# Gated recurrence: both channel halves of the levels' differences on VectorE, where one half was on GpSimd

## The chip, the cores and the metric

The kernel runs on one core of a Trainium2 chip. The metric is the device time of one execution in microseconds (us), the median of several runs. The core has five engines that run their own instruction queues and meet through semaphores: TensorE (PE, with its weight loads as PEld), VectorE (DVE), ScalarE (ACT), GpSimd (POOL) and SyncE (SP, which issues the DMAs here).

## The reference, cut to what matters

The program computes two layers of a decoder for 1024 prompt tokens and 64 sample tokens (8 sequences of 8). One of the three head groups of each layer is a gated linear recurrence with 4 heads of 64 channels, so 256 channels in two halves of 128 partitions:

```
b = cumsum(logf)                                     # per channel, over the tokens of a chunk
att[t, s] = sum_k q[t,k] * exp(b[t,k] - b[s,k]) * k[s,k]   for s <= t
o = att @ v + (q * exp(b)) @ S
S = exp(b_last) * S + (k * exp(b_last - b))^T @ v
```

Then the output of each head is scaled by its root mean square and gated. Everything else of the layer (projection, sparse attention, cross attention, feed-forward) is not touched by the change.

## The kernel before, in words

All of this stands in `mixer_block`, which runs once in each of the two layers. The 1088 tokens lie in nine tiles: eight of 128 prompt tokens and one of 64 sample tokens. In a tile the causal product is split by levels. For a block size m of 64, 32, 16, 8, 4, 2, 1 (`LEVELS`), the queries of the second half of every block of 2m tokens are multiplied with the keys of the first half, both referred to the cumulative sum at the block's middle, so that no exponent is positive. Together with the diagonal (n = 0) that covers every pair of tokens.

Three groups of three tiles (`HG_GROUPS`) with seven levels each give 21 levels L. Each goes through four steps, each on another engine:

1. `diff(eng, ch, L, c)`: two subtractions for the channel half c, lines 816 (keys' side) and 817 (queries' side). Its first act for L > 3 is to wait until TensorE has finished level L - 3, since three buffers `GL[L % 3]` go round. At its end it counts up `s_D[c]`.
2. `level(L)` on ScalarE, line 1120: one Exp over both halves. It waits for both `s_D[0]` and `s_D[1]`.
3. `mult(L)` on GpSimd, lines 1260 and 1261: four multiplications with k and q. At its end line 1263 counts up `s_G`.
4. `heads_att` on TensorE, line 949: for each tile four heads' products into PSUM, in 8 matmul records. It takes turns between two PSUM areas, so a tile waits until the tile before the last one has been kept: `keep_att` on VectorE, line 1353, copies the wanted part out with a mask.

The order is written out by hand. There are 24 slots k (three groups, n = 0 to 7) and six more. In the slot of level L, VectorE does `diff(L + 2, 0)`, then the three `keep_att` of level L; GpSimd does `diff(L + 2, 1)`, then `mult(L + 1)`; ScalarE does the Exp of level L + 1; TensorE does the products of level L. Between them stand, from slot 9 on, the steps that finish a tile: `turn_k` (L963), `tile_out` (L978, L988, L1010), `state` (L1365) and `mean_square` (L1030) with `unit` on VectorE (L1389 to L1394) and a gating product on GpSimd (L1294). Early slots carry single large steps: L1407, L1410 and L1414 on VectorE, the sigmoid of the gates on ScalarE behind slot 7 (L1167, with a table load on either side) and its scaling on GpSimd in slot 8 (L1289), for which it waits.

Of the kernel before, what the change touches and what calls it, by code (L numbers as in the profile page):

```python
# [104 lines left out]
def rows(t):  # L105
    return P if t < NT - 1 else NS
# [177 lines left out]
def chains(e, eng, which):  # L284

    c = Chain(eng, {"dve": e["chd"], "act": e["cha"], "pool": e["chp"]}[which])
    c.n = e["counts"][which]
    return c
# [442 lines left out]
def mixer_block(e):  # L731
# [76 lines left out]
    def diff(eng, ch, L, c):  # L808
        g, n = (L - 1) // 7, (L - 1) % 7 + 1
        m = LEVELS[n - 1]  # L810
        if L > 3:
            eng.wait_ge(s_ap, products_until((L - 4) // 7, (L - 4) % 7 + 1))
        out, b = level_view(L, GL[L % 3], 0)[c], level_view(L, BB, HG_GROUPS[g][0] * P)[c]
        nb = b.shape[1]
        ref = b[:, :, 0, m - 1:m].broadcast_to([P, nb, m])
        ch.mark(eng.tensor_tensor(out[:, :, 0, :], ref, b[:, :, 0, :], ALU.subtract))
        ch.mark(eng.tensor_tensor(out[:, :, 1, :], b[:, :, 1, :], ref, ALU.subtract))
        ch.wait()
        eng.engine_nop().then_inc(s_D[c], 1)
# [11 lines left out]
    with nc.Block() as block:  # L831
# [340 lines left out]
        def _(pool):  # L1172
            ch = chains(e, pool, "pool")
# [57 lines left out]
            for c in range(2):  # L1231
                for part in range(3):
                    a = 512 * part
                    if part < 2:
                        dst, src, n = CB[:, c, a:a + 512], lambda j: UP[:, c, a + j:a + j + 512], 512
                    else:
                        dst, src, n = (CB[:, c, SEQ:TOK].rearrange("p (b s) -> p b s", b=DB),
                                       lambda j: US[:, c, :, j:j + DT], NS)
# [24 lines left out]
                pool.engine_nop().then_inc(s_G, 1)  # L1263

            pool.wait_ge(s_b, 1)
            diff(pool, ch, 1, 1)
            diff(pool, ch, 2, 1)
            mult(1)
            pool.wait_ge(s_fp, 12)
            pool.wait_ge(s_up, 3 * NT)  # L1270
            pool.memset(at("W", 6016, 1536), 0.0).then_inc(s_hz, 1)
            for k in range(len(work)):
                L = nlev(k)
                if L and L + 2 <= 21:
                    diff(pool, ch, L + 2, 1)
                if L and L + 1 <= 21:
                    mult(L + 1)
                if k == len(slots) - 1:
                    pool.wait_ge(s_D[0], 21)
                    pool.wait_ge(s_D[1], 21)  # L1280
                    for h in range(4):
                        pool.tensor_tensor(VB[0:NS, h],
                                           GI[0:NS, NT - 1, h * HD:(h + 1) * HD].unsqueeze(1).broadcast_to([NS, DB, HD]),
                                           e["cs"]("batch")[0:NS].unsqueeze(2).broadcast_to([NS, DB, HD]), ALU.mult
                                           ).then_inc(s_vb, 1)
                if k == 8:
                    pool.wait_ge(s_sg, 2)
                    for c in range(2):
                        ch.mark(pool.tensor_scalar(GG[:, c, :], GG[:, c, :], hgn[:, c:c + 1], None, ALU.mult))  # L1289
                    ch.wait()  # L1290
                for t in todo(k, "norm"):
                    x = YT[:, 2:4, tcol(t)]
                    pool.wait_ge(s_oe, t + 1)
                    pool.tensor_tensor(x, x, GG[:, :, tcol(t)], ALU.mult).then_inc(s_n4, 1)  # L1294
# [3 lines left out]
        def _(dve):  # L1298
            ch = chains(e, dve, "dve")
# [23 lines left out]
                ch.mark(ins)  # L1323
            ch.wait()
            dve.engine_nop().then_inc(s_b, 1)
            diff(dve, ch, 1, 0)
            diff(dve, ch, 2, 0)

            dve.wait_ge(s_up, 3 * NT)
            for c in range(2):  # L1330
# [65 lines left out]
            for k in range(len(work)):  # L1396
                L = nlev(k)
                if L and L + 2 <= 21:
                    diff(dve, ch, L + 2, 0)
                if k < len(slots):  # L1400
                    g, n = slots[k]
                    for t in range(*HG_GROUPS[g]):
                        if t < NT - 1 or n == 0 or LEVELS[n - 1] < DT:
                            keep_att(t, n)
                if k == 1:
                    dve.wait_ge(s_kx, 1)
                    ch(dve.tensor_tensor(KH, KK, KH, ALU.mult))  # L1407
                if k == 2:
                    dve.wait_ge(s_e0, 1)
                    ch(dve.tensor_tensor(QT, GQ, E0, ALU.mult))  # L1410
                    dve.engine_nop().then_inc(s_qs, 1)
                if k == 3:
                    dve.wait_ge(s_cv, 1)
                    ch.mark(dve.tensor_copy(YT[:, 0:2, :], CB))  # L1414
                for t in todo(k, "out"):
                    state(t)
                for t in todo(k, "norm"):
                    dve.wait_ge(s_n2, t + 1)
                    dve.tensor_scalar(VT[t % 2][:, :, 0:rows(t)],
                                      bank(4)[:, 256:512].rearrange("p (c s) -> p c s", c=2)[:, :, 0:rows(t)],  # L1420
                                      1.0 / HD, EPS, ALU.mult, ALU.add).then_inc(s_nv, 1)
                for t in todo(k, "unit"):
                    unit(t)
# [1164 lines left out]
```

## Time and profile before

| what | value |
|---|---|
| median of 3 runs | 4504.32 us (4500.93 to 4510.04) |
| profiled execution | 4521.77 us, span 4519.6 us |
| PE busy | 3930.1 us (87%) |
| DVE busy | 2071.1 us (46%) |
| ACT busy | 982.3 us (22%) |
| POOL busy | 1180.2 us (26%) |

TensorE is the busiest engine over the whole span. The recurrence of the levels takes a small part of it, some 140 us in each layer (from about 557 to 700 us, and again from about 2803 to 2946 us). In the listing of instruction groups, the busy time of a group is a sum over both layers, and "idle before, releaser" tells how long its engine stood still just before those instructions and what ended that. `POOLq L1263` is the semaphore step at the end of `mult`, so a TensorE wait with that name is a wait for a level's multiplications.

### The profile page before, as it was taken

Reading aid. Unit: us, or ns where it says so; the run is one execution under the profiler, and the core shown is the slowest. Engines: PE = TensorE matmul, PEld = TensorE weight load, DVE = VectorE, ACT = ScalarE, POOL = GpSimd, SP = SyncE. Lnnn points to the kernel's source line nnn. Section 1 sums busy time; section 2 is a strip of 40 time slices with the busy share of each in tenths; the row PEclk is TensorE's granted clock in tenths of the full one; section 3 lists DMA queues with packets and bytes.
Section 4 is the critical chain, followed back from the end, with each engine's and each line's share of the span. In section 5 each row is a group of like instructions: output and inputs, shape, how many; then the busy total and the mean of one; then the engine's idle time right before and its main releaser. Section 6 shows DMA issues by size and latency. Waiting matters only on the chain. (4 is left out here: it accounts for less than half of the span.)

```text
span 4519.6 us, 50484 instructions
## 1 busy us (share of the span) xinstructions
PE 3930.1 (87%) x19162; PEld 2702.0 (60%) x19162; DVE 2071.1 (46%) x4141; ACT 982.3 (22%) x1926; POOL 1180.2 (26%) x1043
## 2 busy tenths in 40 slices
PE   5899987769897999999768999877698979999996
PEld 3344564424455889889543445634244668988984
DVE  3699555412043333333637995553130433333336
ACT  2301224410132111112222012344001221211212
POOL 2004661122023122112320156512230221211213
PEclk8899957869997999999878999588799979999998
DMA  3111002252202111111021110023602021111111
GB/s 132 39 40 37 15 1 81 97 185 76 93 19 75 37 37 56 37 37 46 0 70 39 42 44 5 2 80 112 214 31 93 19 75 37 56 37 37 49 35 40
DMA packets 143022, 254.97 MB, mean 56 GB/s; under 512 B 24577, under 2 KB 76162, under 8 KB 142594
## 3 DMA queue, kind: packets, MB, share of 16 engines
q1 hardware_dynamic: 130562, 215.00, 14.0%
q0 software_dynamic: 12288, 37.76, 2.5%
q8 instruction: 98, 1.61, 0.1%
q14 instruction: 74, 0.61, 0.0%
HBM read 231.31 MB, written 21.42 MB: 56 GB/s over the span
## 5 line engine op out<-in xcount | busy, mean ns | idle before, releaser
L2342 PE MATMUL ps<-ffn_parts 128*128 128x512 f32 (+1 forms) x3456 | 809.9, 394 | 20.0 <-DVE arena L2467 20.0
L2332 PE MATMUL ps<-ffn_parts 128*128 128x384 f32 (+1 forms) x4608 | 776.7, 329 | 38.5 <-POOL ffn_parts L2415 38.5
L2332 PEld LDWEIGHTS ps<-ffn_parts 128*128 128x128 f32 x4608 | 773.0, 189 | 43.2 <-POOL ffn_parts L2415 38.9
L2342 PEld LDWEIGHTS ps<-ffn_parts 128*128 128x128 f32 (+1 forms) x3456 | 628.9, 183 | 189.9 <-DVE arena L2467 37.5
L2467 DVE TENSOR_TENSOR arena<-arena,ps 128x1024 f32<-128x1024 f32 (+1 forms) x288 | 351.4, 1220 | 342.2 <-PE ps L2342 338.0
L889 PE MATMUL ps<-arena,arena_rest 128*128 128x512 f32 (+1 forms) x1152 | 379.7, 492 | 3.7 <-PEq L445 2.7
L899 PE MATMUL ps<-arena_rest,arena 128*128 128x512 f32 (+3 forms) x864 | 318.7, 526 | 2.3 <-ACT arena_rest L1072 2.3
L889 PEld LDWEIGHTS ps<-arena,arena_rest 128*128 128x128 f32 x1152 | 191.8, 193 | 193.7 <-issue 192.3
L2420 POOL TENSOR_TENSOR ffn_parts<-arena,ffn_parts 128x1024 fp32r<-128x1024 f32 x64 | 153.5, 2399 | 589.1 <-ACT ffn_parts L2376 589.1
L322 DVE TENSOR_SCALAR_CACHE_REDUCE arena_rest<-arena_rest,small 128x384 bf16<-128x384 f32 (+4 forms) x330 | 278.9, 876 | 2.1
L1924 PE MATMUL ps<-arena_rest,arena 128*128 128x512 f32 (+1 forms) x576 | 255.4, 603 | 21.3 <-DMA arena_rest<-in_w_out 21.3
L2459 DVE TENSOR_TENSOR arena<-arena 128x384 f32<-128x384 f32 (+1 forms) x96 | 73.7, 793 | 387.6 <-ACT arena L2395 387.6
L899 PEld LDWEIGHTS ps<-arena_rest,arena 128*128 128x128 f32 (+1 forms) x864 | 157.7, 185 | 142.4 <-issue 130.9
L1493 POOL DMA_INDIRECT arena_rest<-in_kv,kv_rows x128 | 129.9, 1015 | 408.6 <-ACT arena L1652 278.7
L1853 POOL TENSOR_TENSOR arena<-arena,arena_rest 128x1024 f32<-128x1024 f32 (+1 forms) x36 | 84.5, 2346 | 533.9 <-DVE arena L1845 533.9
L2376 ACT CAST ffn_parts<-arena 128x1024 fp32r<-128x1024 f32 x64 | 67.2, 1050 | 631.8 <-PE ps L2342 618.2
L1924 PEld LDWEIGHTS ps<-arena_rest,arena 128*128 128x128 f32 (+1 forms) x576 | 106.7, 188 | 160.2 <-issue 136.8
L2415 POOL TENSOR_TENSOR ffn_parts<-ffn_raw,ffn_parts 128x512 fp32r<-128x512 f32 x64 | 96.9, 1525 | 310.0 <-ACT ffn_parts L2373 310.0
L318 DVE TENSOR_SCALAR_CACHE_REDUCE arena_rest<-arena_rest,small 128x1088 bf16<-128x1088 f32 (+1 forms) x132 | 168.1, 1311 | 2.3
L949 PE MATMUL ps<-arena_rest 64*128 64x64 f32 (+2 forms) x1088 | 127.6, 405 | 45.6 <-POOLq L1263 23.9
L2415 POOL TENSOR_TENSOR ffn_parts<-arena,ffn_parts 128x512 fp32r<-128x512 f32 x64 | 82.1, 1294 | 307.9 <-ACT ffn_parts L2373 307.9
L2459 DVE TENSOR_TENSOR ffn_raw<-ffn_raw 128x384 f32<-128x384 f32 (+1 forms) x96 | 48.5, 533 | 241.8 <-ACT ffn_raw L2395 241.8
(290 smaller groups left out, 5148.9 us busy)
## 6 DMA issues: line engine op xcount, KB each, us to landing
arena<-in_w_down SPq DMA_DIRECT2D x32, 1024.0 KB, 7.8
arena_rest<-in_kv SPq DMA_DIRECT2D x96, 256.0 KB
arena_rest<-in_w_in SPq DMA_DIRECT2D x10, 2048.0 KB, 8.2
ffn_raw<-in_w_up SPq DMA_DIRECT2D x16, 1024.0 KB, 5.9
arena<-in_w_up SPq DMA_DIRECT2D x16, 1024.0 KB, 5.9
out_y_prompt<-arena SPq DMA_DIRECT2D x3, 4096.0 KB, 11.9
arena<-in_kv SPq DMA_DIRECT2D x32, 256.0 KB
arena<-out_y_prompt SPq DMA_DIRECT2D x2, 4096.0 KB, 24.9
```

What stands on the lines that cost most here:

```text
L318: ch.mark(dve.tensor_scalar(M16[:, moff:moff + w], S[:, off:off + w], thr[:, i:i + 1], None, op, ALU.add, accum_out=cnt[:, i:i + 1]))
L322: ch.mark(dve.tensor_scalar(M16[:, moff:moff + w], S[:, off:off + w], thr[:, i:i + 1], None, op, ALU.add, accum_out=cnt[:, i:i + 1]))
L889: ins = pe.matmul(ps[:, (f % 2) * 1536 + a:(f % 2) * 1536 + b], buf[:, k, c * P:(c + 1) * P], XT[:, k, a:b], start=(k == 0), stop=(k == KC ...
L899: ins = pe.matmul(bank(6 + u % 2, w)[0:R, :], XT[:, k, tcol(t)], buf[:, k, c0:c0 + w], start=(k == 0), stop=(k == KC - 1))
L949: ins = pe.matmul(second(ps[0:R, a:a + R], m), lhs[part, c, cols], second(rhs[part, c, cols], m), start=True, stop=True)
L1493: pool.indirect_dma_start(KV[b % 3][1][:, pg, :], None, i["kv"].rearrange("n p w -> (n p) w"), bass.IndirectOffsetOnAxis(ap=e["kvrow"][:, ...
L1924: ins = pe.matmul(bank(2 * (t % 2) + a)[0:R, :], YT[:, k, tcol(t)], WO[:, k, 512 * a:512 * a + 512], start=(k == 0), stop=(k == KC - 1))
L2332: ins = pe.matmul(bank(3 * c + b, y - x), w[:, k, :], h[:, k, x:y], start=(k == 0 and h is HH and w is WH), stop=(k == KC - 1 and w is WL))
L2342: ins = pe.matmul(bank(b0 + a)[0:R, :], u[:, c, tcol(t)], d[:, c, 512 * a:512 * a + 512], start=(c == 0 and u is UH and d is DH), stop=(c ...
L2415: pool.tensor_tensor(WL[:, ks, :], WU[n][:, ks, c * P:(c + 1) * P], WH[:, ks, :], ALU.subtract).then_inc(s_uh, 1)
L2420: pool.tensor_tensor(DL[:, c, :], WD[:, c, :], DH[:, c, :], ALU.subtract).then_inc(s_dl, 1)
L2467: dve.tensor_tensor(X[0:R, t, :], X[0:R, t, :], ps[0:R, b0:b0 + 1024], ALU.add).then_inc(s_ad, 1)
```

## The change

`diff(L, 1)` moves from GpSimd's program to VectorE's, for all 21 levels. On VectorE it stands directly behind `diff(L, 0)`. Nothing else is changed: the same elements, the same semaphores, the same buffers.

```diff
             pool.wait_ge(s_b, 1)
-            diff(pool, ch, 1, 1)
-            diff(pool, ch, 2, 1)
             mult(1)
...
             for k in range(len(work)):
                 L = nlev(k)
-                if L and L + 2 <= 21:
-                    diff(pool, ch, L + 2, 1)
                 if L and L + 1 <= 21:
                     mult(L + 1)
...
             dve.engine_nop().then_inc(s_b, 1)
-            diff(dve, ch, 1, 0)
-            diff(dve, ch, 2, 0)
+            for n in range(1, 3):
+                for c in range(2):
+                    diff(dve, ch, n, c)
...
                 L = nlev(k)
                 if L and L + 2 <= 21:
                     diff(dve, ch, L + 2, 0)
+                    diff(dve, ch, L + 2, 1)
```

The order of VectorE before, in the slot of level 4 and the start of level 5's (L816 and L817 are the two subtractions, L819 the count, L1353 the three tiles kept):

```order
L816 TENSOR_TENSOR arena_rest<-arena_rest 128x96x2
L817 TENSOR_TENSOR arena_rest<-arena_rest 128x96x2
L819 ISA
L1353 COPY_PREDICATED arena_rest<-msk,ps 128x32x8 x3
L816 TENSOR_TENSOR arena_rest<-arena_rest 128x192
```

And the same place on VectorE in the changed kernel, whose line 1350 is line 1353 of before:

```order
L816 TENSOR_TENSOR arena_rest<-arena_rest 128x96x2
L817 TENSOR_TENSOR arena_rest<-arena_rest 128x96x2
L819 ISA
L816 TENSOR_TENSOR arena_rest<-arena_rest 128x96x2
L817 TENSOR_TENSOR arena_rest<-arena_rest 128x96x2
L819 ISA
L1350 COPY_PREDICATED arena_rest<-msk,ps 128x32x8 x3
```

Two subtractions and a count more now stand ahead of the three tiles that VectorE keeps for TensorE.

On GpSimd, around the scaling of the gates in slot 8 (L1289, L1285 in the changed kernel), with the difference marked:

```order
 L1263 ISA
-L1289 TENSOR_SCALAR arena_rest<-arena_rest,par 128x1088 x2
-L816 TENSOR_TENSOR arena_rest<-arena_rest 128x12x16
-L817 TENSOR_TENSOR arena_rest<-arena_rest 128x12x16
-L819 ISA
+L1285 TENSOR_SCALAR arena_rest<-arena_rest,par 128x1088 x2
 L1260 TENSOR_TENSOR arena_rest<-arena_rest 128x6x32
 L1261 TENSOR_TENSOR arena_rest<-arena_rest 128x6x32
```

The multiplications of level 9 now follow the scaling directly; before, a half of level 10's differences stood between them.

VectorE before in the slot of level 13, where the four instructions of `unit` (L1389 to L1394) lie ahead of the differences:

```order
L1389 TENSOR_TENSOR arena_rest<-arena_rest 128x2x128
L1390 SCALAR_TENSOR_TENSOR arena_rest<-arena_rest 128x2x128
L1391 SCALAR_TENSOR_TENSOR arena_rest<-arena_rest 128x2x128
L1394 TENSOR_TENSOR arena<-arena,arena_rest 128x2x128
L816 TENSOR_TENSOR arena_rest<-arena_rest 128x2x64
L817 TENSOR_TENSOR arena_rest<-arena_rest 128x2x64
L819 ISA
L1353 COPY_PREDICATED arena_rest<-msk,ps 128x128x2 x3
```

The same place in the changed kernel:

```order
L1391 TENSOR_TENSOR arena<-arena,arena_rest 128x2x128
L816 TENSOR_TENSOR arena_rest<-arena_rest 128x2x64
L817 TENSOR_TENSOR arena_rest<-arena_rest 128x2x64
L819 ISA
L816 TENSOR_TENSOR arena_rest<-arena_rest 128x2x64
L817 TENSOR_TENSOR arena_rest<-arena_rest 128x2x64
L819 ISA
L1350 COPY_PREDICATED arena_rest<-msk,ps 128x128x2 x3
```

Here too the three kept tiles move behind one more pair.

## Rows read from the trace of the kernel before

**Rows 1.** Stretches, one per layer: start:end, length, busy by engine, clock, DMA.

```profile
530.00:700.00 170.00, 139.62 (x933) 97.58 (x931) 89.95 (x182) 47.69 (x91) 91.04 (x142) 0.60 0.03 7
2776.00:2947.00 171.00, 139.65 (x933) 97.60 (x931) 90.22 (x184) 47.69 (x91) 91.29 (x142) 0.60 0.03 7
```

**Rows 2.** Waits of TensorE, 530 to 700: us in total, times, longest.

```profile
PE ps L949 <- POOLq L1263: 11.8, 8, 4.5
PE ps L949 <- DVE arena_rest L1353: 9.7, 10, 2.6
```

**Rows 3.** Line 816, both layers: duration ns min/median/max, starts, forms.

```profile
L816 DVE TENSOR_TENSOR arena_rest<-arena_rest x42: 274/360/1227, 532.8 to 2904.3; 128x192 f32<-128x192 f32 x28, 128x128 f32<-128x128 f32 x8, 128x160 f32<-128x160 f32 x6
L816 POOL TENSOR_TENSOR arena_rest<-arena_rest x42: 399/507/2551, 532.9 to 2903.0; 128x192 f32<-128x192 f32 x28, 128x128 f32<-128x128 f32 x8, 128x160 f32<-128x160 f32 x6
```

**Rows 4.** Timeline, levels 5 to 6: start, us, engine, line, [idle before <-releaser].

```profile
579.46 0.51 POOL L816 TENSOR_TENSOR arena_rest<-arena_rest 128x192 f32<-128x192 f32 x1
579.47 2.82 PE L949 MATMUL ps<-arena_rest 64*128 64x64 f32 x24 [0.61 <-POOLq L1263]
579.52 0.66 DVE L817 TENSOR_TENSOR arena_rest<-arena_rest 128x192 f32<-128x192 f32 x1
...
580.65 0.68 POOL L1260 TENSOR_TENSOR arena_rest<-arena_rest 128x192 f32<-128x192 f32 x1
...
583.36 3.08 PE L949 MATMUL ps<-arena_rest 64*128 64x64 f32 x24 [1.06 <-POOLq L1263]
```

**Rows 5.** Timeline, level 4's third tile waiting for a kept tile.

```profile
577.26 0.77 DVE L1353 COPY_PREDICATED arena_rest<-msk,ps 128x256 f32<-128x256 uint8 x2
...
577.75 1.12 PE L949 MATMUL ps<-arena_rest 64*128 64x64 f32 x8 [0.81 <-DVE arena_rest L1353]
...
579.25 0.35 DVE L816 TENSOR_TENSOR arena_rest<-arena_rest 128x192 f32<-128x192 f32 x1
```

**Rows 6.** Timeline, slot of level 10: differences with GpSimd idle.

```profile
606.40 2.83 PE L949 MATMUL ps<-arena_rest 64*128 64x64 f32 x24
...
606.90 0.35 DVE L816 TENSOR_TENSOR arena_rest<-arena_rest 128x192 f32<-128x192 f32 x1
...
607.57 0.44 DVE L1353 COPY_PREDICATED arena_rest<-msk,ps 128x256 f32<-128x256 uint8 x1
```

**Rows 7.** Timeline: VectorE and GpSimd instructions that overlap.

```profile
561.77 2.86 DVE L1407 TENSOR_TENSOR arena_rest<-arena_rest 128x2176 f32<-128x2176 f32 x1
562.30 2.77 POOL L1260 TENSOR_TENSOR arena_rest<-arena_rest 128x192 f32<-128x192 f32 x1
```

**Rows 8.** Timeline, slot of level 13.

```profile
624.82 0.76 DVE L816 TENSOR_TENSOR arena_rest<-arena_rest 128x128 f32<-128x128 f32 x1
...
626.30 1.31 DVE L1353 COPY_PREDICATED arena_rest<-msk,ps 128x256 f32<-128x256 uint8 x2
...
627.08 1.12 PE L949 MATMUL ps<-arena_rest 64*128 64x64 f32 x8 [2.64 <-DVE arena_rest L1353]
```

**Rows 9.** Timeline, from the differences of level 17 to the products of level 16.

```profile
640.24 0.44 POOL L816 TENSOR_TENSOR arena_rest<-arena_rest 128x128 f32<-128x128 f32 x1
...
641.15 0.46 POOL L1260 TENSOR_TENSOR arena_rest<-arena_rest 128x128 f32<-128x128 f32 x1
...
643.34 1.97 PE L949 MATMUL ps<-arena_rest 64*128 64x64 f32 x16 [1.44 <-POOLq L1263]
```

**Rows 10.** Timeline, the chain from level 7's Exp to level 9's products.

```profile
580.71 0.84 ACT L1120 ACTIVATE arena_rest<-arena_rest 128x768 f32<-128x768 f32 x1 [2.55 <-POOLq L819]
...
586.19 0.85 ACT L1120 ACTIVATE arena_rest<-arena_rest 128x768 f32<-128x768 f32 x1
...
590.83 6.06 POOL L1289 TENSOR_SCALAR arena_rest<-arena_rest,par 128x1088 f32<-128x1088 f32 x2
...
598.07 0.59 POOL L1260 TENSOR_TENSOR arena_rest<-arena_rest 128x192 f32<-128x192 f32 x1
...
600.52 2.83 PE L949 MATMUL ps<-arena_rest 64*128 64x64 f32 x24 [2.75 <-POOLq L1263]
```

## The prediction, made before the changed kernel was run

> **What bounds the kernel now.** I read the busy times of the two stretches first, then TensorE's waits in one of them, then the timeline slot by slot. Only the stretches that hold the recurrence matter: line 816 first and last starts inside them in both layers [rows 3], and the two are alike (139.62 and 139.65 us of TensorE, 91.04 and 91.29 us of GpSimd) [rows 1]. So I work out one layer and double it.
>
> No engine fills the stretch: TensorE is busy 140 of 170 us, VectorE 90, GpSimd 91 [rows 1]. The reader should look at who holds TensorE up. It waited 11.8 us in 8 places for a level's multiplications on GpSimd, the longest 4.5, and 9.7 us in 10 places for tiles that VectorE had to keep [rows 2]. The change gives to the first and takes from the second, and the two are nearly equal.
>
> Slot by slot there are three regimes. From level 4 to level 7 GpSimd sets the pace: level 5's products start at 579.47 and level 6's at 583.36, 3.89 us apart, and the last wait to end is GpSimd's both times [rows 4]. Those 3.89 us are the pair of subtractions, 579.46 to 580.65 (1.19 us), and the four multiplications, 580.65 to 583.36 (2.71 us) [rows 4]. Between level 7 and level 9 a chain through ScalarE and GpSimd's scaling of the gates ends at level 9's products, for which TensorE waited 2.75 us [rows 10]. From level 10 on TensorE's own chain of finishing steps sets the pace, and levels follow without a wait, as level 10 does at 606.40 [rows 6], but for a wait on VectorE at level 13 [rows 8] and one on GpSimd at level 16 [rows 9].
>
> **What the change removes.** From GpSimd, 42 pairs, one for each level and layer. One costs 1.19 us in the slot of level 5 [rows 4] and 0.91 us in group three (640.24 to 641.15) [rows 9]. Over the 21 levels that is some 22 us of GpSimd per layer, and nearly all of it is beside other work; what counts is only where TensorE waits for GpSimd.
>
> **What it adds.** To VectorE, 42 pairs and their counts. The pair comes ahead of the three kept tiles, so behind it are queued: the first kept tile of the level, TensorE's third tile (which needs that PSUM area back), and all that TensorE does next. One pair with GpSimd idle takes 606.90 to 607.57, 0.67 us [rows 6]. One pair while GpSimd multiplies takes 624.82 to 626.30, 1.48 us [rows 8]. The trace shows no two pairs in a row on VectorE, so I bound them: 1.3 us with GpSimd idle, 3.0 us under the multiplications. Both rows agree with line 817, which took 0.66 us beside GpSimd's line 816 of 0.51 us [rows 4], where 816 alone takes 0.35 [rows 6].
>
> VectorE's large multiplication L1407 (2.86 us) and GpSimd's L1260 (2.77 us) also ran as if one had stopped the other: L1260 usually takes 0.6 [rows 7, 10]. The Trainium skill says of this, on the page SBUF — State Buffer, section Who interferes with whom, that a VectorE instruction with two SBUF inputs and a GpSimd instruction that reads SBUF take the shared port pair by turns, each for its whole length. L1407 agrees. Behind GpSimd's L1289, two instructions in 6.06 us [rows 10], the rule would hold a subtraction for up to 3.0 us, but the longest of the 42 on VectorE took 1.227 us [rows 3], so "whole length" is not what the trace shows there. Taken literally it would add some 1.5 us per layer in the slot of level 8.
>
> **Levels 1 to 9.** VectorE's own cycle is the two pairs plus what lies from the first kept tile to the next slot's first subtraction, 577.26 to 579.25, 2.0 us [rows 5]. In it TensorE's third tile starts at 577.75 [rows 5]. The slot stays at GpSimd's old 3.89 us while the two pairs take less than 1.9 us; this is the point from which the change turns. Where do they fall? A level's multiplications begin about 1.0 us after its differences are done (Exp of 0.84 us [rows 10] and two handovers) and last 2.5 to 2.7, so they end some 3.6 us after. The next slot's subtractions begin 2.0 us after the same moment. The first 1.6 us are therefore under the multiplications (two subtractions at 0.74), the last two are nearly free (0.33 each): 2.1 us. The slot comes to 4.1 us instead of 3.89: GpSimd's relief of 1.19 us is taken back by VectorE, 0.2 us too much.
>
> Level 7's differences are behind the second pairs in the slots of levels 3, 4 and 5, three times 0.67 us and a little of the port, so 2.3 us later. Level 7's Exp moves from 580.71 to 583.0. Level 8's follows 5.48 us later, with the sigmoid between (586.19 less 580.71) [rows 10], so 588.5 to 589.35. The multiplications of level 8 take 2.45 us (as 598.07 to 600.52 for level 9 [rows 10]), L1289 6.06, the multiplications of level 9 another 2.45, and no pair stands between: 600.3 and, with handovers, 600.4, against 600.52. TensorE on its side arrives later than before (level 8's third tile at about 598, since its differences meet L1289), but the old wait of 2.75 us covers that. Term: -0.1 us. Bounds: if level 7's differences were not late at all, -2.4; if each pair paid 1.48 us and level 8's third tile slipped past the cover, +2.8.
>
> **Levels 10 to 14.** Here no wait for GpSimd is there to be saved. At level 10 the first kept tile started 1.17 us after the products (606.40 to 607.57) [rows 6]; 0.67 later is 1.84, its end 0.49 further (577.26 to 577.75 [rows 5]) is 2.33, while TensorE is ready for its third tile after two tiles, 1.9 us (two thirds of 2.83). So +0.4; the kept tile's end may release a little sooner, and I take +0.3. Levels 11, 12 and 14 are of this kind; at level 11, where `state` is not ahead of the pair, it is less: 0.15, 0.3 and 0.35. Level 13 is the dear one: the third tile already waited 2.64 us for VectorE, whose differences came behind `unit` and under GpSimd's multiplications [rows 8]. The second pair goes wholly to the path: 1.3 us. Sum: 0.3 + 0.15 + 0.3 + 1.3 + 0.35 = +2.4 us. Bounds: +0.7 (one free pair at level 13 only) and +6.7 (five pairs, 1.35 each on the path).
>
> **Levels 15 to 21.** Level 16's multiplications start 0.91 us earlier, as the pair before them goes, and TensorE had waited 1.44 us for them [rows 9]: -0.85, since VectorE's pairs now meet them. Levels of 64 to 8 tokens have only two tiles here, so the kept tile hides. Level 19 has a third: +0.3. Sum: -0.55; bounds -1.4 and +1.
>
> **Sum.** -0.1 + 2.4 - 0.55 = +1.75 us per layer, +3.5 in both. The profiled execution of 4521.77 us (span 4519.6) would be 4525.3; it lies 17.5 us above the median of 4504.32, to which I add the same 3.5: 4508 us. The terms' bounds add to -3.1 and +10.5 per layer, so -6 and +21.
>
> **The clock.** The granted clock averages 0.60 of full speed over the stretch [rows 1]. That costs the levels little: 24 of their matmuls take 2.82 us at 579.47 and 2.83 at 606.40 [rows 4, 6]. But a shift of the stretch's end may move where the clock changes behind it; I leave 2 or 3 us for that on either side.
>
> **The rivals.** *VectorE becomes the bound (slower).* Both pairs of every slot run under the multiplications, 3.0 us, and the slots of levels 4 to 7 take 5.0 us: past the point of 1.9 us. Levels 1 to 9 end +2.8 us and 10 to 14 +6.7: +9.5 per layer, 4523 us. For it speak the 1.48 us at level 13 [rows 8]; against it, GpSimd now multiplies only 2.7 of some 4 us. The skill's rule above leads here too.
>
> *GpSimd's relief comes through (faster).* Of the 11.8 us that TensorE waits for GpSimd, 4.5 belong to L1407 and stay [rows 2]; were the other 7.3 all saved and VectorE's pairs hidden, 14.6 us in both layers, so 4490 us. The waits on VectorE, 9.7 us in 10 places [rows 2], speak against it: VectorE has little room in just these slots. The Trainium skill points this way as well, on the page GPSIMD Engine Reference, section Key points, by which VectorE is about twice as fast in elementwise work; the rows give only 360 against 507 ns for line 816 [rows 3].
>
> *Nothing is decided by it at all.* The pairs hide on both sides and the time is the old one; this falls together with my forecast in what can be measured.
>
> **How the numbers follow.** About 0.2%, 9 us, is what a measurement of this kernel can tell from no change. My forecast lies inside it, and so does the third rival: together 0.56. The slower rival, with the upper part of my own bounds (levels 1 to 14 dearer than taken), 0.30. The faster rival, with the lower part, 0.14. The range from 4494 to 4524 takes in the slow rival and most of the way to the fast one.
>
> **What would show it.** In the changed kernel's profile GpSimd should have no line 816, and VectorE 84 instances of it, with a mean above the old one; TensorE's waits for GpSimd should fall by more than 4 us per layer and those for VectorE rise by more; level 5 to level 6 should take about 4.1 us; level 9 should start within 1 us of where it did; level 13's wait should grow from 2.64 to near 4 us. I am wrong if the two pairs take clearly under 1.9 us at levels 4 to 7 (then it is faster), or 2.9 and more (then slower), or if level 9's start follows VectorE instead of GpSimd.

## The result

The changed kernel took 4521.65 us in the median of 6 runs (4516.09 to 4523.38), the kernel before 4505.81 us in the 6 runs beside it: a ratio of 1.0034, with a 95% interval from 1.0022 to 1.0046. It is slower by 15.8 us, more than the 0.2% that can be told from no change. The forecast was 4508 us; the range up to 4524 held the time, the likeliest case did not happen.

The two profiled executions say nothing of this by their spans. The page of the changed kernel begins:

```profile
span 4519.8 us, 50486 instructions
PE 3924.3 (87%) x19162; PEld 2701.3 (60%) x19162; DVE 2096.7 (46%) x4225; ACT 982.3 (22%) x1926; POOL 1141.8 (25%) x959
```

The span is 4519.8 us, against 4519.6 for the profiled execution of the kernel before, since that one lay some 16 us above its kernel's median and this one (4521.9 us) lies on its own. So what the change did must be read inside a piece of the program that both traces hold. I take the **stretch**: from the first product of a level (the diagonals', line 949, at 556.63 us before and 557.98 after) to the first product of the attention behind it (701.20 and 707.21). It took 144.57 us before and 149.23 after in layer 1, and 144.80 and 149.20 in layer 2: 4.66 and 4.40 us longer, 9.1 in both.

Where it waits, in the two views of the changed kernel that answer to [rows 1, 2]; first the stretches (start:end, length, busy of TensorE, its loads, VectorE, ScalarE, GpSimd, clock, DMA), then TensorE's waits in the first:

```profile
530.00:706.00 176.00, 141.26 (x936) 98.31 (x934) 103.47 (x224) 48.33 (x92) 72.10 (x100) 0.60 0.03 7
2773.00:2949.00 176.00, 140.82 (x935) 98.10 (x933) 103.41 (x226) 47.90 (x92) 72.07 (x100) 0.60 0.03 7
...
PE ps L949 <- DVE arena_rest L1350: 21.9, 19, 3.6
PE ps L949 <- POOLq L1263: 4.0, 2, 3.7
```

The change does what it says: 19 us of GpSimd's work are gone and VectorE has some 13 more. TensorE's waits for GpSimd's multiplications fell from 11.8 to 4.0 us, those for VectorE's kept tiles rose from 9.7 to 21.9. What was won, 7.8 us, is less than what was lost, 12.2, by 4.4 us. The granted clock over these windows is 0.60 as before. In both kernels it falls from 1.00 to 0.50 (from 2.4 to 1.2 GHz) some 7 us into the stretch, in the wait ahead of level 2's products, and is 0.50 to the stretch's end, so it has no part in this.

Line 816 of the changed kernel, to set beside [rows 3]:

```profile
L816 DVE TENSOR_TENSOR arena_rest<-arena_rest x84: 276/354/742, 534.2 to 2907.0; 128x192 f32<-128x192 f32 x56, 128x128 f32<-128x128 f32 x16, 128x160 f32<-128x160 f32 x12
```

There are 84 on VectorE, none on GpSimd, and the median did not rise (354 against 360 ns): about half of them still ran at the 0.35 us that one takes alone.

The slots of levels 5 and 6 in the changed kernel, the same place as [rows 4] (start, us, engine, line, idle before and releaser). Each TensorE row here begins with a third tile, not with a new level: at 581.57 with that of level 4, behind which level 5 starts without a wait at 582.48, and at 585.95 with that of level 5, behind which level 6 starts at 586.86. Both steps are 4.38 us.

```profile
581.57 2.82 PE L949 MATMUL ps<-arena_rest 64*128 64x64 f32 x24 [2.53 <-DVE arena_rest L1350]
582.12 0.68 POOL L1260 TENSOR_TENSOR arena_rest<-arena_rest 128x192 f32<-128x192 f32 x1 [1.95 <-ACT arena_rest L1120]
582.74 0.44 DVE L1350 COPY_PREDICATED arena_rest<-msk,ps 128x256 f32<-128x256 uint8 x1 [0.88 <-PE ps L949]
582.76 0.68 POOL L1261 TENSOR_TENSOR arena_rest<-arena_rest 128x192 f32<-128x192 f32 x1
583.07 0.58 DVE L816 TENSOR_TENSOR arena_rest<-arena_rest 128x192 f32<-128x192 f32 x1
583.39 0.80 POOL L1260 TENSOR_TENSOR arena_rest<-arena_rest 128x192 f32<-128x192 f32 x1
583.58 0.83 DVE L817 TENSOR_TENSOR arena_rest<-arena_rest 128x192 f32<-128x192 f32 x1
584.15 0.79 POOL L1261 TENSOR_TENSOR arena_rest<-arena_rest 128x192 f32<-128x192 f32 x1
584.45 0.70 DVE L816 TENSOR_TENSOR arena_rest<-arena_rest 128x192 f32<-128x192 f32 x1
585.08 0.35 DVE L817 TENSOR_TENSOR arena_rest<-arena_rest 128x192 f32<-128x192 f32 x1
585.47 0.76 DVE L1350 COPY_PREDICATED arena_rest<-msk,ps 128x256 f32<-128x256 uint8 x2
585.57 0.84 ACT L1120 ACTIVATE arena_rest<-arena_rest 128x768 f32<-128x768 f32 x1 [3.53 <-DVEq L819]
585.95 2.83 PE L949 MATMUL ps<-arena_rest 64*128 64x64 f32 x24 [1.55 <-DVE arena_rest L1350]
```

The reader should see three things. GpSimd's multiplications for level 6 are done at 584.94, but TensorE goes on only at 585.95, with level 5's third tile, released by VectorE's kept tile, and so comes to level 6 only at 586.86. The two pairs run from 583.07 to 585.47, 2.40 us, and three of the four subtractions lie under the multiplications (0.58, 0.83, 0.70 us; the fourth, alone, 0.35). And ahead of the pairs VectorE stood idle for 0.88 us, waiting for TensorE's tile (third line): time in which it could have subtracted, had the order let it.

The wait at level 9, the place of the last line of [rows 10]:

```profile
600.42 0.34 DVE L816 TENSOR_TENSOR arena_rest<-arena_rest 128x192 f32<-128x192 f32 x1
...
602.39 0.78 DVE L1350 COPY_PREDICATED arena_rest<-msk,ps 128x256 f32<-128x256 uint8 x2
602.75 0.59 POOL L1261 TENSOR_TENSOR arena_rest<-arena_rest 128x192 f32<-128x192 f32 x1
602.88 1.12 PE L949 MATMUL ps<-arena_rest 64*128 64x64 f32 x8 [1.19 <-DVE arena_rest L1350]
603.93 0.69 PE L963 MATMUL ps<-cst,arena_rest 128*128 128x128 f32 x2
...
604.55 1.76 PE L949 MATMUL ps<-arena_rest 64*128 64x64 f32 x14
```

GpSimd was done at 603.34. TensorE would not have started level 9 then: its third tile of level 8 ran until 604.00, because VectorE had kept the tile before it only from 602.39, behind two pairs; then came a turn, and level 9 at 604.55. Before, TensorE stood ready here for 2.75 us [rows 10].

### The profile page after: what moved, and what is told of

Read it like the earlier page. It is cut to its first block and busy times, and to the rows that moved or that the text cites. A ratio compares the mean times of both kernels' runs of the same rounds, so it can differ in the third digit from the quotient of the medians.

```text
span 4519.8 us, 50486 instructions
## 1 busy us (share of the span) xinstructions
PE 3924.3 (87%) x19162; PEld 2701.3 (60%) x19162; DVE 2096.7 (46%) x4225; ACT 982.3 (22%) x1926; POOL 1141.8 (25%) x959
```

## The experiments

Each kernel was timed in five rounds beside the kernel before, and its stretch read from its own trace. First, all of them in one table: the stretch of layer 1 in two parts, from its start to level 9's first product and from there to the attention (us), and the ratio to the kernel before. In layer 2 the whole stretch is the same within 0.3 us. The median of the kernel before in the same rounds was 4506.5 to 4507.0 us (4505.8 beside the changed kernel, which was timed as told above); the ratio is not exactly that of the medians.

| kernel | to level 9 | from there | stretch | median | ratio, 95% interval |
|---|---|---|---|---|---|
| before | 43.89 | 100.68 | 144.57 | | 1 |
| before itself again | 43.87 | 100.65 | 144.52 | 4509.04 | 1.0005 [0.9996, 1.0014] |
| pad | 43.91 | 100.62 | 144.53 | 4509.55 | 1.0002 [0.9993, 1.0011] |
| changed | 46.57 | 102.66 | 149.23 | 4521.65 | 1.0034 [1.0022, 1.0046] |
| early | 46.52 | 100.66 | 147.18 | 4514.67 | 1.0022 [1.0013, 1.0031] |
| late | 42.79 | 102.68 | 145.47 | 4513.62 | 1.0017 [1.0007, 1.0026] |
| psum | 41.54 | 102.63 | 144.17 | 4512.34 | 1.0011 [1.0002, 1.0020] |
| behind | 45.26 | 97.74 | 143.00 | 4505.72 | 1.0003 [0.9994, 1.0012] |
| around | 43.28 | 98.83 | 142.11 | 4507.26 | 1.0003 [0.9994, 1.0011] |
| split_behind | 44.53 | 98.75 | 143.28 | 4505.31 | 0.9999 [0.9991, 1.0008] |
| merged | 44.28 | 100.88 | 145.16 | 4509.39 | 1.0010 [1.0001, 1.0019] |
| merged_behind | 43.09 | 97.89 | 140.98 | 4503.63 | 0.9991 [0.9982, 1.0000] |
| merged_behind2 | 43.09 | 97.61 | 140.70 | 4503.28 | 0.9991 [0.9982, 0.9999] |
| merged_behind_mult | 43.36 | 97.07 | 140.43 | 4503.02 | 0.9994 [0.9985, 1.0002] |

The theory after the result: VectorE's second pair of a level lies on TensorE's path in two ways. Under the multiplications it is dear (a matter of the port that both share), and it holds up the kept tiles behind it in VectorE's order (a matter of place). Rivals: only the order matters; only the port matters; or the loss comes from elsewhere in the program.

**The kernel before against itself.** No edit.

> The kernel before, unchanged, timed against itself. It shows what a comparison of this kernel can resolve: I expect a ratio within 0.15% of 1. Its profile tells whether the first one of before (4521.77 us, some 16 us above its median) was a chance: I expect an execution nearer to 4506 us, with the recurrence's stretch again 144.6 us from the first diagonal product (556.63 in the first profile) to the first product of the attention behind it (701.2).

It came to 1.0005, with the stretch at 144.52 and 144.73 us. The profiled execution took 4515.1 us, not near 4506 as expected. The stretch repeats to a tenth; the rest of the program does not: the span less both stretches was 4230.2 us in the first trace of this kernel and 4223.8 in this one.

**early and late: half of the change each.** The second half's subtractions are on VectorE for levels 1 to 9 only, or for levels 10 to 21 only.

```
-        eng.engine_nop().then_inc(s_D[c], 1)
+        eng.engine_nop().then_inc(s_D[2 if c and moved(L) else c], 1)
...
-                    diff(dve, ch, L + 2, 1)
+                    if moved(L + 2):
+                        diff(dve, ch, L + 2, 1)
```

> Only the second halves of levels 1 to 9 go to VectorE, the others stay on GpSimd. The theory that VectorE's queue ahead of the kept tiles costs the time, level by level, expects what the two traces show up to level 9's start, 2.7 us later in each layer, so about +5.5 us, unless level 9's wait for GpSimd (the half of level 10's differences stands there again, 1.1 us) adds to it: +5 to +8 us. A rival, that all of it comes from levels 10 to 21, where TensorE's own chain has no slack, expects 0 to +2 us here.

> Only the second halves of levels 10 to 21 go to VectorE. The same theory expects the rest of the difference: levels 10 to 14 lost 2.9 us, level 16 won 1.15, level 20 lost 0.3, so +2.1 us per layer and +4 us in all, and level 8's third tile behind the scaling of the gates may add 1 us per layer. The rival that the late levels carry it all expects +12 to +16 us. If early and late add to about 9 us and not to the 15.8 measured for the whole change, the missing 6 us lie outside the levels (where the clock changes behind the stretch).

The parts add up in the table's columns: early has the whole delay to level 9 (46.52 against 46.57) and none behind it, late has all of that behind it (102.68 against 102.66). And late is 1.1 us faster to level 9 than the kernel before, although it moves only pairs of level 10 and above: that of level 10, which took the time between GpSimd's 6 us of scaling (over at 596.89) and level 9's multiplications (598.07) [rows 10], no longer stands there. So GpSimd's relief is real; in the changed kernel the delay of the pairs before it covers it. Both halves lose: early 2.6 us a layer up to level 9, late 2.0 behind it (0.9 over its whole stretch). The times lie above what I had expected, +9.9 us for early (5 to 8 expected) and +7.7 for late (4 expected): each carries a surplus of its own outside the stretch, 4.7 and 6.2 us, which comes up again under pad.

**psum: the port.** In levels 3 to 9 the differences take their reference from a piece of PSUM bank 7 instead of SBUF, and add, so the differences are not the reference's; count, place and order of the instructions stay.

```
+        if 3 <= L <= 9:
+            ref = bank(7)[:, P:P + nb * m].rearrange("p (n m) -> p n m", m=m)
+            ch.mark(eng.tensor_tensor(out[:, :, 0, :], ref, b[:, :, 0, :], ALU.add))
+            ch.mark(eng.tensor_tensor(out[:, :, 1, :], b[:, :, 1, :], ref, ALU.add))
```

> The changed kernel, but in the differences of levels 3 to 9 the reference operand comes from a PSUM bank that nothing writes then, with an addition in place of the subtraction, so each of these instructions has one SBUF input instead of two; the values of the recurrence are other ones. Same number and size of instructions. The theory that the port shared with GpSimd makes the pairs dear (2.4 to 3 us for two under the multiplications) expects two pairs in 1.3 to 1.4 us, 3.3 to 3.5 us from level to level at levels 4 to 7 instead of 4.4 to 5.0, level 9 about 3 to 5 us earlier in its stretch than in the changed kernel, and a time 6 to 10 us below it. The rival that the count of instructions on VectorE alone is the cost expects the pairs and the time to stay within 2 us of the changed kernel's.

The slot of level 5 of this kernel (its TensorE rows begin with third tiles too):

```profile
579.82 2.82 PE L956 MATMUL ps<-arena_rest 64*128 64x64 f32 x24 [1.72 <-DVE arena_rest L1357]
...
581.64 0.68 POOL L1267 TENSOR_TENSOR arena_rest<-arena_rest 128x192 f32<-128x192 f32 x1
581.98 0.35 DVE L818 TENSOR_TENSOR arena_rest<-ps,arena_rest 128x192 f32<-128x192 f32 x1
582.25 0.35 DVE L819 TENSOR_TENSOR arena_rest<-arena_rest,ps 128x192 f32<-128x192 f32 x1
582.28 0.68 POOL L1268 TENSOR_TENSOR arena_rest<-arena_rest 128x192 f32<-128x192 f32 x1
...
583.13 2.83 PE L956 MATMUL ps<-arena_rest 64*128 64x64 f32 x24 [0.48 <-DVE arena_rest L1357]
```

With one input from PSUM a subtraction takes 0.35 us under the multiplications, and these take 0.68 instead of 0.80. Two pairs are 1.31 us (581.33 to 582.64) instead of 2.40, the slot 3.31 instead of 4.38, and level 9 starts 5.0 us earlier than in the changed kernel, 2.3 earlier than before. The port is shown as a cause. The Trainium skill (SBUF — State Buffer, Who interferes with whom) says that a VectorE instruction with at most one SBUF input, outside the modes that use both of its ports, does not contend with GpSimd; this trace agrees (0.35 and 0.68 us). The rival "only the order" falls for levels 1 to 9.

**behind, around, split_behind: the place.** behind has both pairs behind the first kept tile of the level, around the first pair ahead of it and the second behind it. split_behind is the kernel before, a pair on each engine, with VectorE's behind the kept tile. The edit of around, against the changed kernel:

```
                     diff(dve, ch, L + 2, 0)
-                    diff(dve, ch, L + 2, 1)
...
                             keep_att(t, n)
+                        if t == HG_GROUPS[g][0] and L and L + 2 <= 21:
+                            diff(dve, ch, L + 2, 1)
```

> The changed kernel with both halves of the differences behind the first kept tile of the slot instead of ahead of all three. Same instructions on each engine. The theory that the cost is what stands ahead of the kept tile that TensorE's third tile waits for expects that wait to go: levels 10 to 12 and 14 as in the kernel before, level 13 even 1.5 us better than before, levels 4 to 7 some 3.6 us apart, and the stretch from the first diagonal product to the attention at 141 to 143 us (before 144.6, changed 149.2), so 12 to 16 us below the changed kernel. The rival that VectorE simply has too much to do in the slots (pairs under the port and kept tiles, whatever the order) expects levels 4 to 7 at 4.3 us or more and a stretch of 147 us or more.

> The changed kernel, all subtractions on VectorE, the first half's ahead of the first kept tile and the second half's behind it. If what costs is only that the kept tile is behind a second pair, it takes away what levels 10 to 14 lost (2.85 us per layer), but leaves two pairs in each cycle of VectorE, so levels 1 to 9 keep most of their +2.7: stretch 145 to 146 us, ratio 1.001. Rival (the length of the cycle alone decides): stretch as changed, 149.2 us, ratio 1.003. If it reaches the 143.0 us of the kernel with both pairs behind the kept tile, half of the move is enough.

> The kernel before with its split between the engines kept (one channel half on each), and only VectorE's half moved behind the first kept tile of the level. It asks whether the place of the subtractions matters with no second pair in it. Place theory: at levels 4 to 7 GpSimd keeps the slot at about 3.9 us as before, while from level 10 on the first kept tile comes a pair earlier, so the wait of level 13 (2.64 us) shrinks by about 1.3 us and those of levels 10, 12 and 14 by a few tenths: stretch of a layer from 144.6 to about 142.7 us, time -3.5 us, ratio 0.999. Rival (a late subtraction delays the level after next, so nothing is gained): stretch 144 to 145 us, ratio 1.000.

From level 9 on, all three come to 97.7 to 98.8 us, 1.9 to 2.9 us less than the kernel before and 3.8 to 4.9 less than the changed one. There the cost was the place. For the wait at level 13, whose like before is in [rows 8], the changed kernel has the first line below and behind has the second:

```profile
633.56 1.12 PE L949 MATMUL ps<-arena_rest 64*128 64x64 f32 x8 [3.33 <-DVE arena_rest L1350]
```

```profile
628.55 1.12 PE L949 MATMUL ps<-arena_rest 64*128 64x64 f32 x8 [0.97 <-DVE arena_rest L1350]
```

Up to level 9 I had expected around to keep most of the delay, since VectorE still has two pairs in each of its cycles. It did not: 43.28 us, less than the kernel before. Its slot of level 5:

```profile
579.21 2.82 PE L949 MATMUL ps<-arena_rest 64*128 64x64 f32 x24 [0.37 <-DVE arena_rest L1350]
579.30 0.35 DVE L816 TENSOR_TENSOR arena_rest<-arena_rest 128x192 f32<-128x192 f32 x1
579.57 0.35 DVE L817 TENSOR_TENSOR arena_rest<-arena_rest 128x192 f32<-128x192 f32 x1
...
580.36 0.43 DVE L1350 COPY_PREDICATED arena_rest<-msk,ps 128x256 f32<-128x256 uint8 x1 [0.44 <-PE ps L949]
...
582.72 3.08 PE L949 MATMUL ps<-arena_rest 64*128 64x64 f32 x24 [0.69 <-POOLq L1263]
```

One pair now runs at 579.30 to 579.92, alone and in the time in which VectorE waits for TensorE's tile in any case; that wait is 0.44 instead of 0.88 us. The slot is 3.51 us instead of 4.38, and what releases level 6's products is GpSimd again. A VectorE cycle is thus not "the pairs plus 2.0 us": part of the 2.0 is a wait that can take a pair. With both pairs there (behind) one of the two is out in the open again, and level 9 is at 45.26. For these levels I had expected 3.6 us a slot of behind; they were 4.4 to 4.8 us, VectorE's again, as the rival said, while its whole stretch of 143.0 was as the theory said.

split_behind moved where I had said from level 9 on, but gave 0.6 us back before it; the time, 0.9999, can't be told from the kernel before.

**merged and merged_behind: one pair for both halves.** The four subtractions of a level are two, over 384 elements each; at the old place (merged) or behind the first kept tile.

```
-        out, b = level_view(L, GL[L % 3], 0)[c], level_view(L, BB, HG_GROUPS[g][0] * P)[c]
-        nb = b.shape[1]
+        out, b = both_view(L, GL[L % 3], 0), both_view(L, BB, HG_GROUPS[g][0] * P)
+        nb = b.shape[2]
```

> The changed kernel with one subtraction over both channel halves instead of two (two instructions per level on VectorE instead of four, one count instead of two), at the changed kernel's place. The same elements. If the price of a pair is mostly its number of instructions and turns at the port, both halves together take 1.0 to 1.7 us instead of 1.3 to 2.9, levels 4 to 7 come at 3.2 to 3.7 us and the stretch ends near 143 us; if it is the elements, the slots stay near 4.4 us and the stretch above 147 us.

> Both together: one subtraction over both halves, behind the first kept tile. By the first theory GpSimd's multiplications (2.5 to 2.7 us) and TensorE's products (2.8 us) are then what is left: levels 4 to 7 about 3.1 us apart, the stretch 139 to 141 us, some 8 us below the kernel before in both layers, if nothing outside the stretch takes it back. The rival, that a change of VectorE's program costs some 5 us outside the stretch in the timed runs (all four altered kernels so far lie 5 to 6 us above what their stretches explain), expects only 3 us below the kernel before.

> The merged subtractions behind the first kept tile once more, unchanged, because its ratio of 0.9991 [0.9982, 1.0000] could not be told from 1. If its trace (stretch 141.0 us against 144.6, 3.6 us in each layer) is what counts, -4 to -7 us and a ratio of 0.9985 to 0.9992; if it is no gain, 1.000.

Merging is worth 4.1 us a layer to the changed kernel (149.23 to 145.16), place and merging together 8.3 (140.98). One over 384 elements took 0.55 us alone and up to 1.04 beside GpSimd, and in the slots of levels 4 to 6 a merged pair took 1.6 to 2.0 us where two separate pairs took 2.1 to 2.4. That is less than I had expected: merged's slots of levels 5 and 6 were 3.7 and 4.0 us and its stretch 145.2, not near 143, and merged_behind's levels 4 to 7 were 3.7 to 4.6 us apart, not 3.1. merged_behind is faster than the kernel before in both timings, 0.9991 and 0.9991, some 4 us. The intervals end at 1.0000 and 0.9999, so the times alone leave a doubt; but its stretches are 3.6 to 3.9 us shorter in all four layers of two traces, and the stretch repeats to 0.3 us.

**merged_behind_mult: GpSimd's multiplications merged as well.**

```
-                for c in range(2):
-                    ch.mark(pool.tensor_tensor(out[c][:, :, 0, :], out[c][:, :, 0, :], kk[c][:, :, 0, :], ALU.mult))
-                    ch.mark(pool.tensor_tensor(out[c][:, :, 1, :], out[c][:, :, 1, :], q[c][:, :, 1, :], ALU.mult))
+                for a, f in ((0, kk), (1, q)):
+                    ch.mark(pool.tensor_tensor(out[:, :, :, a, :], out[:, :, :, a, :], f[:, :, :, a, :], ALU.mult))
```

> All subtractions on VectorE, one instruction over both channel halves, behind the first kept tile, and now GpSimd's multiplications too as one instruction over both halves (two per level instead of four). Theory: GpSimd's fixed cost of two instructions per level goes from the path where TensorE waits for it (levels 3 to 9 and 16): 0.1 to 0.3 us a level, stretch from 141.0 to 139.5 us, ratio 0.998. Rival (the length goes by elements, and a longer GpSimd instruction holds VectorE longer): stretch 141 us or more, ratio 0.999 or above.

The stretch fell by 0.3 to 0.6 us, about a third of what I had expected, and the time did not change measurably (0.9994 against 0.9991). A merged multiplication took 0.99 us alone, where two separate ones took 0.59 each, so GpSimd's instructions go mostly by their elements. And the rival's second half came true: the longest subtraction of the levels took 1.52 us in this kernel (from 583.21, beside a multiplication of 1.55) and 1.04 in merged_behind.

**pad: the rest of the loss.** Twice the longer stretch is 9.1 us, the measured loss 15.8. By their ratios all kernels with moved subtractions lie 3.3 to 6.5 us above what their stretches say; the kernel before run again, pad and split_behind 1.0 to 2.4. This surplus is not firm: each ratio is known to about 4 us, by the medians the two kinds overlap (merged 1.5, behind 2.2 against 1.7 to 2.7), and in the traces the span less both stretches is 4218.0 to 4223.6 us in the ten of the first kind and 4211.5 to 4230.3 in the four others, whose mean is only 1.5 us lower. pad is the kernel before with 63 more instructions without effect a layer on VectorE, issued while it waits ahead of the recurrence: had the mere count of VectorE's instructions been the cause, it would show.

```
+            dve.wait_ge(s_kk, 1)
+            for _ in range(63):
+                dve.engine_nop()
```

> The kernel before with 63 empty instructions per layer more on VectorE, in the 24 us in which it waits for the logarithm anyway (63 is what the change added to its program). The stretch stays at 144.6 us. Whoever holds that a longer VectorE program costs 5 to 6 us outside the stretch expects +5 us; whoever takes the surplus for scatter of the comparison expects 0 within 4 us.

It is 1.0002 with the old stretch; the 5 us that the count would cost lie at the upper end of its interval (1.0011), so the count is very likely not it. The traces show one place: the attention right behind the stretch, from the products of line 1528 to those of line 1567. In the eight layers of the four kernels whose subtractions are still split (before, the same again, pad, split_behind) it took 148.1 to 151.5 us, mean 149.5, five of them under 148.7; in the twenty layers of the other ten traces 149.2 to 151.1, mean 150.7. The two kinds overlap here too: in the first trace of the kernel before it took 151.4 us in both layers, longer than the changed kernel's 150.0 and 151.0. At its start the gathers of the page table begin 0.3 us earlier after the memset in all kernels of the second kind. The kernel before, run again, and the changed kernel:

```profile
2944.45 0.52 POOL L1488 MEMSET arena_rest<- 128x512 f32 x1 [8.38 <-POOLq L831]
2945.53 1.10 POOL L1493 DMA_INDIRECT arena_rest<-in_kv,kv_rows  x1 [0.56 <-issue]
...
2965.50 0.37 ACT L1648 COPY arena_rest<-ps 128x256 f32<-128x256 f32 x1 [10.32 <-remote]
```

```profile
2949.72 0.53 POOL L1486 MEMSET arena_rest<- 128x512 f32 x1 [8.39 <-POOLq L831]
2950.51 1.11 POOL L1491 DMA_INDIRECT arena_rest<-in_kv,kv_rows  x1 [0.27 <-issue]
...
2973.24 0.37 ACT L1646 COPY arena_rest<-ps 128x256 f32<-128x256 f32 x1 [11.56 <-remote]
```

Then ScalarE stands for 10 to 12 us (the last line of each), and in the same time VectorE (6.1 us at a time in the former, 7.5 in the latter) and TensorE (9.1 and 10.5), while the 16 gathers and other loads fill the DMA engines (a share of 1.00 from 2956 to 2966 us in the former); the length of that stop varies by some us from layer to layer. Of the 6.7 us, 2.3 would be of this place by the means. Why the gathers start earlier, whether that lengthens the stop, and what the three engines wait for there, no run has shown; the DMA records of that time hold four or five packets of the instruction queues among the others, and whether the engines waited for those was not tested. The remaining 4.4 us are within the interval of the ratio (0.12% is 5.4 us). So the 9.1 us in the stretches are explained, and the rest of the 15.8 stays open.

## Why the prediction was wrong in its likeliest case

**What bounds the kernel** held: TensorE goes from waiting on GpSimd to waiting on VectorE, as the waits above show, and so did the point of 1.9 us from which the change turns: a slot was the two pairs and 2.0 us both in the changed kernel (2.40 and 4.38) and in psum (1.31 and 3.31). The forecast was that the two nearly cancel; they don't.

**Levels 1 to 9** is the term that failed: -0.1 us taken, +2.68 measured (43.89 to 46.57), just under its upper bound of +2.8. Two steps of it were wrong.

- The pairs' length was put at 2.1 us, the slot at 4.1. The pairs took 2.40 us at levels 5 and 6 (2.0 to 2.7 in the slots of levels 2 to 8), the slots 4.38 and 4.67. I had let two of four subtractions fall under the multiplications; it was three, since both sides get longer: the multiplications beside them take 0.80 instead of 0.68 and so reach further. Level 7's Exp came 3.5 us late, not 2.3 (24.08 to 27.59 us from the stretch's start).
- Level 9's wait was taken to be ended by GpSimd, with 2.75 us of cover for TensorE's own lateness. That lateness exceeded the cover (level 8's third tile started 39.40 us into the stretch before and 44.90 in the changed kernel, 5.5 us later), and level 9 followed VectorE. GpSimd's own chain was late as well: it was done 45.36 us into the stretch, when level 9 had started at 43.89 before. This was named as one of the signs that would make the forecast wrong, and the price as the bound; I gave it too little weight.

**Levels 10 to 14** were nearly right: +2.4 taken, +2.85 measured. By levels, from the start of one's products to the next: +0.61, +0.55, +0.61, +0.70, +0.39, against 0.3, 0.15, 0.3, 1.3, 0.35. Level 13 was overpriced (its wait grew from 2.64 to 3.33 us, not to near 4: two pairs took 2.36 us there, 630.42 to 632.78, where one had taken 1.48), levels 10 to 12 underpriced: at these levels the second pair, 0.66 us with GpSimd idle, lies almost whole on the path.

**Levels 15 to 21**: -0.55 taken; measured -1.15 at level 16 and +0.30 at level 19's third tile, -0.85 in sum.

**The sum** was +1.75 us a layer and came out at +4.66, 2.9 more, of which the first term has 2.8. Outside the stretch I had nothing but 2 or 3 us for the clock; there the loss was larger, some 6.7 us, which stays open for the most part. That the range held the time owes something to luck: its bounds were added up from terms of the stretch, and the stretches account for only 9.1 us of the 15.8. **The slower rival**, at 4523 us, lies near the measured time, but not by its working: its slots of 5.0 us and its +6.7 for levels 10 to 14 did not come; it had +9.5 us a layer where 4.66 were measured, and the rest of the program filled the gap. **The faster rival** is right in its first half, as late and around show: where VectorE has room, GpSimd's relief comes through.

**Smaller readings.** The prediction sets 2.82 us at 579.47 beside 2.83 at 606.40 to say that the clock costs the levels little, but the clock was 0.50 at both. In the kernel before, eight of these matmuls took 0.66 us at a granted clock of 1.00 (first line) and 1.12 us at 0.50 (second):

```profile
559.73 0.66 PE L949 MATMUL ps<-arena_rest 64*128 64x64 f32 x8 [0.18 <-DVE arena_rest L1353]
```

```profile
573.27 1.12 PE L949 MATMUL ps<-arena_rest 64*128 64x64 f32 x8 [1.98 <-DVE arena_rest L1353]
```

Both kernels pay that alike, so the forecast does not hang on it. The prediction also expected the mean of line 816 on VectorE to rise; it fell, from 492 to 425 ns. And its doubt that a subtraction is held for the whole length of GpSimd's scaling was right, while beside the multiplications it is held to their end, as the last section shows.

## What to carry to other kernels

Moving work from an engine that is waited for to one whose results are also waited for moves the wait; before counting the relief, list what stands behind the new place in that engine's order, and look there for a stop that the work could fill (here 0.88 us per slot: one pair put in it turned the stretch's loss of 4.7 us a layer into a gain of 2.5, though the whole time, 1.0003, only came back to the old one). When an engine takes over the second half of a piece of work, issue both halves as one instruction. And size the profiled stretch against itself, not the whole span: the executions of the kernel before ran from 4498 to 4522 us, while its stretch repeated within 0.3.

## What the runs showed of the hardware

- A VectorE subtraction over 192 elements with both inputs in SBUF took 0.35 us alone and mostly 0.58 to 0.84 beside GpSimd's multiplications, which went from 0.68 to 0.80; with one input in PSUM it took 0.35 beside them and left them at 0.68. In the slot of level 5 shown above the two take turns of a whole multiplication: the three lengthened subtractions end at 583.65, 584.41 and 585.15, each 0.21 or 0.22 us after the multiplication that was running when it began (583.44, 584.19 and 584.94). One of GpSimd's small multiplications again stretches beside VectorE's large one, as in [rows 7], and ends 0.45 us after it:

```profile
563.79 2.74 DVE L1405 TENSOR_TENSOR arena_rest<-arena_rest 128x2176 f32<-128x2176 f32 x1
564.22 2.76 POOL L1261 TENSOR_TENSOR arena_rest<-arena_rest 128x192 f32<-128x192 f32 x1
```

- GpSimd's scaling (two instructions of 3.03 us each) did not hold VectorE so. In late the second of them ran from 593.93 to 596.96, and of the four subtractions inside it the first took 1.21 us and the other three 0.35 each:

```profile
590.91 6.05 POOL L1295 TENSOR_SCALAR arena_rest<-arena_rest,par 128x1088 f32<-128x1088 f32 x2
...
594.10 1.21 DVE L819 TENSOR_TENSOR arena_rest<-arena_rest 128x192 f32<-128x192 f32 x1
595.23 0.35 DVE L820 TENSOR_TENSOR arena_rest<-arena_rest 128x192 f32<-128x192 f32 x1
595.62 0.35 DVE L819 TENSOR_TENSOR arena_rest<-arena_rest 128x192 f32<-128x192 f32 x1
595.89 0.35 DVE L820 TENSOR_TENSOR arena_rest<-arena_rest 128x192 f32<-128x192 f32 x1
```

- With the DMA engines full of gathers and loads, TensorE and ScalarE stood for 9.1 to 11.6 us at the start of the attention and VectorE for 6.1 and 7.5 in the same time, in both of the layers shown above, and for VectorE and ScalarE the records name no instruction of the core that released them.
